# A hybrid mixer and mixture-of-experts layer: the conditioning sums moved to VectorE, the mixer's end, the norm and the router cut into halves and quarters

**Profiler page.** One profiled execution on the slowest core, in us unless ns is written; L12 is line 12 of the kernel. 1 busy time (PEld: TensorE's weight loads), 2 busy tenths in 40 slices (PEclk: granted clock), 3 DMA queues, 4 the chain that ended last, 5 costly groups with the idle time before them and its releaser, 6 DMA issues.

```text
span 1214.6 us, 14433 instructions
## 1 busy us (share of the span) xinstructions
PE 1097.8 (90%) x5111; PEld 450.8 (37%) x5112; DVE 413.1 (34%) x557; ACT 221.3 (18%) x310; POOL 92.5 (8%) x30
## 2 busy tenths in 40 slices
PE   4877998889999999999999999999999999999996
PEld 1765756633333333323322333332323333333332
DVE  0566687633222223222222222222222222222323
ACT  2657733511100100000000000010100010010002
POOL 0146653100000000000000000000000000000000
PEclk9889999789999999999999999999999999999998
DMA  8977764858999999999999999999999997999993
GB/s 338 392 280 254 246 236 157 318 220 316 426 422 424 421 424 423 423 422 424 424 423 424 423 424 422 424 422 424 421 425 421 425 421 287 425 424 422 424 422 138
DMA packets 66952, 456.34 MB, mean 376 GB/s; under 512 B 7670, under 2 KB 8666, under 8 KB 18714
## 3 DMA queue, kind: packets, MB, share of 16 engines
q1 hardware_dynamic: 64416, 453.14, 91.1%
q10 hardware_dynamic: 2522, 3.01, 0.8%
HBM read 455.08 MB, written 1.05 MB: 376 GB/s over the span
## 4 chain that ended last, share of the span: by engine, by line
PE 49%; DMA 31%; DVE 10%; ACT 4%; SPq 4%; issue 2%; DVEq 0%
PE ps L722 22%; DMA late<-in_w_gu 20%; PE ps L748 12%; DMA ring<-in_w_gu 9%; SPq L328 4%; DVE w_lo L1145 3%; PE ps L709 3%; DVE area L1328 2%; DVE area L1325 1%; DVE area L1322 1%; DMA ring<-in_ada_w 1%; PE ps L733 1%; PE ps L507 1%; ACT area L1016 1%; PE ps L508 1%
## 5 line engine op out<-in xcount | busy, mean ns | idle before, releaser
L722 PE MATMUL ps<-ring,area 128*64 128x512 f32 x1848 | 418.0, 597 | 18.7 <-DMA ring<-in_w_gu 15.4
L722 PEld LDWEIGHTS ps<-ring,area 128*64 128x64 f32 x1848 | 128.1, 137 | 298.4 <-issue 239.5
L1351 DVE TENSOR_TENSOR merged<-merged,ps 128x2048 f32<-128x2048 f32 x33 | 75.5, 2288 | 372.2 <-PE ps L709 372.2
L1016 ACT ACTIVATE area<-area 128x512 f32<-128x512 f32 x33 | 20.8, 630 | 566.4 <-DVE area L1322 566.4
L1322 DVE TENSOR_SCALAR area<-ps 128x512 f32<-128x512 f32 x33 | 22.8, 692 | 286.9 <-PE ps L722 286.9
L748 PE MATMUL ps<-late,area 128*64 128x512 f32 x512 | 113.4, 595 | 5.2 <-ACT area L1020 5.2
L1145 DVE TENSOR_TENSOR w_lo<-ring,w_hi 128x1024 fp32r<-128x1024 f32 x42 | 101.8, 2449 | 46.0 <-ACT w_hi L863 45.9
L1082 POOL TENSOR_TENSOR vu<-merged,spread 128x1024 f32<-128x1024 f32 x1 | 2.4, 2359 | 982.0 <-DVE merged L1406 982.0
L722 PE MATMUL ps<-late,area 128*64 128x512 f32 x264 | 63.1, 599 | 9.3 <-DMA late<-in_w_gu 9.3
L709 PE MATMUL ps<-ye,area 64*128 64x512 f32 x272 | 67.6, 615 | 0.7 <-issue 0.7
L748 PE MATMUL ps<-area 128*64 128x512 f32 x272 | 62.1, 598 | 5.6 <-ACT area L1020 5.6
(11 more groups left out here) (219 smaller groups left out, 991.2 us busy)
## 6 DMA issues: line engine op xcount, KB each, us to landing
ring<-in_w_gu SPq DMA_DIRECT2D x224, 1024.0 KB, 24.7
late<-in_w_dn SPq DMA_DIRECT2D x32, 2048.0 KB, 27.6
late<-in_w_gu SPq DMA_DIRECT2D x32, 1024.0 KB, 26.1
area<-in_w_dn SPq DMA_DIRECT2D x32, 1024.0 KB, 25.8
ring<-in_ada_w SPq DMA_DIRECT2D x24, 1024.0 KB, 7.1
const<-in_w_dn SPq DMA_DIRECT2D x16, 1024.0 KB, 26.2
vu<-in_w_dn SPq DMA_DIRECT2D x16, 1024.0 KB, 26.7
ring<-in_w_in SPq DMA_DIRECT2D x14, 1024.0 KB, 8.1
```

Of the source, the lines that this page charges most:

```text
L722: last = mm(o, xg[:, kk % 4, (kk // 4) * CAP:(kk // 4 + 1) * CAP], slot_at(at)[:, c0:c0 + BANK], start=False, stop=(kk == GU_UNITS - 1))
L1351: V.tensor_tensor(yacc[:, :, :], yacc[:, :, :], ps[:, TURN:8, :].rearrange("p (t h) n -> p t (h n)", t=TT), ALU.add)\
```

**Starting point.**

| | us |
|---|---|
| median of 3 runs | 1213.15 |
| the profiled execution | 1216.35 |
| its span, first to last instruction | 1214.6 |
| PE busy | 1097.8 |
| DVE busy | 413.1 |
| ACT busy | 221.3 |
| POOL busy | 92.5 |

**Task.**

```
mod = silu(c) @ ada_w + ada_b                     # ada_w 1024 x 6144, six vectors of 1024
h = rmsnorm(x, pre1_g) * (1 + scale1) + shift1
p = h @ w_in                                      # 1024 x 3584: q, k, v, u, gates
attn = stick_breaking_attention(q, k, v)          # 4 heads x 64, causal
pool = multi_scale_pool(u, pool_w, ...)           # windows 2, 4, 8, 16
merged = sig(g_a) * (attn @ w_br_attn) + sig(g_p) * (pool @ w_br_pool)
x = x + gate1 * rmsnorm(merged @ w_out, post1_g)
h = rmsnorm(x, pre2_g) * (1 + scale2) + shift2
top 4 of 32 experts by h @ router_w + router_b, softmax of the four
y = sum of gate * expert(h): (up + 1) * gate_ * sigmoid(1.702 gate_), clamped, w_gu 1024 x 2048, w_dn 1024 x 1024
x = x + gate2 * rmsnorm(y, post2_g)
```

**Modification.** In the streams: the ring no longer waits for rows_in, b_gu comes once (0.26 MB, on ACT's queue behind the small vectors), and the ada units stand at other places. DVE does weighing and adding of ada1 and ada2 in one instruction per half unit; ACT's `weigh` and POOL's `add` are gone. b_gu is rounded between the head's steps (ACT rounds, DVE subtracts into the next 32 partitions). Copies move from DVE to ACT: vu, mixT and the first spread. Idle products stand behind kk = 5 and 6 of ada0 and four behind its columns. br_pool's last unit ends by quarters, halves of merged are turned as they are ready, and w_out 0 starts behind the first. The norm of y, x1, its turn and the router go by quarters (128 tokens x 512 channels); the router writes four partial sums to four groups of 32 partitions, folded by a product with row_of. One idle product stands behind it, the count behind the rank, base and ends behind the first biases. In the loop the affine step has two halves, gate-and-up waits for each, and the scatter moves from behind kk = 1 to behind kk = 4. The wait for chunks_ready ahead of PE's loop is gone. The diff, cut to its core:

```diff
-POOL_ADA = [(f"ada{j}", k) for j in (1, 2) for k in range(DB)]
+SUM_ADA = [(f"ada{j}", k) for j in (1, 2) for k in range(DB)]
-for _i, _unit in enumerate(_weights):
-    MIX_UNITS += [_unit] + POOL_ADA[_i:_i + 1]
+ADA_BEHIND = {("w_in", 3): 1, ("w_in", 4): 1, ("w_in", 6): 1, ("w_in", 7): 1, ("w_in", 9): 1, ("w_in", 10): 1,
+              ("w_in", 12): 1, ("w_in", 13): 3, ("br_attn", 0): 2, ("br_pool", 0): 2, ("br_pool", 1): 2}
...
-            sp.wait_ge(rows_in, 16 * len(ROWS))
...
# PE
+                    if kk in (DB - 3, DB - 2):
+                        keep_busy(1, 7)
...
             ada_cols(0, 5)
+            keep_busy(4, 7)
...
             in_block(6)
+            pe.wait_ge(s["attnT_ready"], 1)
+            ada_summed(1, 4)
...
             last.then_inc(s["pool_done"], 1)
+            ada_cols(1, 4)
             pe.wait_ge(s["attnT_ready"], 1)
-            ada_summed(1, 4)
...
             pe.wait_ge(act_lo_ready, 5)
+            pe.wait_ge(s["mod_ready"], 2)
             for i in range(3):
                 project_split("br_pool", i, 4, PB)
+            turn_merged(0)
             pe.wait_ge(s["brA_ready"], 4)
-            ada_cols(1, 0)
-            ada_summed(2, 1)
...
+            pe.wait_ge(act_lo_ready, 6)
             project_split("w_out", 0, 0, DB)
+            turn_merged(1)
+            pe.wait_ge(act_lo_ready, 7)
+            project_split("w_out", 1, 0, DB)
+            ada_summed(2, 6)
+            pe.wait_ge(act_lo_ready, 8)
+            spread_over(1, 4)
+            project_split("w_out", 2, 0, DB)
             pe.wait_ge(act_lo_ready, 9)
+            ada_cols(2, 7)
...
+            for n, (t, h) in enumerate(quarters):
...
+                for g in range(4):
+                    last = mm(ps[32 * g:32 * g + 32, 4 + t, 0:P], rw_sb[:, 4 * h + g, :],
+                              h2T[:, 4 * h + g, t * P:(t + 1) * P], start=(h == 0), stop=(h == 1))
+            for t in range(TT):
+                pe.wait_ge(s["partial_ready"], t + 1)
+                last = mm(ps[:, 0, t * EXPERTS:(t + 1) * EXPERTS], partial[:, t, :], k("row_of")[:, 0:EXPERTS],
+                          start=True, stop=True)
-            keep_busy(2)
+            keep_busy(1, GATHER)
...
-                    if kk == 1:
+                    if kk == 4:
                         scatter(g)
...
# ACT
+                A(vu[:, t, (n - 1) * BANK:n * BANK], ps[:, 2 * (n - 1) + t, :], ACT.Copy).then_inc(s["vu_ready"], 1)
...
# DVE
+                    for h in range(2):
+                        at = slice(h * D, (h + 1) * D)
+                        total, new, by = ada_sum[1 + n // DB][:, at], slot_of(u)[:, at], cact[:, n % DB, 0:1]
...
+                            ins = V.scalar_tensor_tensor(out=total, in0=new, scalar=by, in1=total, op0=ALU.mult,
+                                                         op1=ALU.add)
...
+            split_lo(*range(4, 8))
+            ada(0)
+            split_lo(8, 9)
+            ada(1)
+            split_lo(*range(10, 14))
+            ada(2)
+            split_lo(14, 15)
+            ada(3)
...
+            split_lo(*range(16, 20))
+            ada(4)
+            split_lo(20, 21)
+            ada(5)
+            split_lo(*range(22, 26))
+            ada(6)
+            split_lo(26, 27)
+            ada(7)
+            split_lo(28, 29)
+            mod_rows(1, 4)
+            ada(8, 9)
+            split_lo(30)
+            ada(10, 11)
             dve.wait_ge(s["pool_done"], 1)
...
             act_lo_from(5, poolT, 0, PB)
+            mod_cols(1, 4)
+            factor(1, 2 * DB, "post1_g", 0.0).then_inc(s["mod_ready"], 1)
+            ada(12, 13)
             split_lo(31)
...
+            split_lo(32)
+            ada(14)
+            split_lo(33)
+            ada(15)
+            split_lo(34)
...
+            gated(0, 0)
+            gated(1, 0)
+            gated(0, 1)
+            merged_lo(0)
+            gated(1, 1)
+            split_lo(35)
+            merged_lo(1)
```

More of the change, by code:

```diff
@@ L453, in ada_cols, with keep_busy @@
                 last.then_inc(s["modcol_done"], 1)
-            def keep_busy(products):
+            def keep_busy(products, bank):
                 for _ in range(products):
-                    mm(ps[:, GATHER, :], ident, x_sb[:, 0, 0:BANK], start=True, stop=True)
+                    mm(ps[:, bank, :], ident, x_sb[:, 0, 0:BANK], start=True, stop=True)
             def spread_over(n, bank):
@@ L854, in _, with round_bias, split_hi @@
             A(csig[:, :], col("c"), ACT.Sigmoid).then_inc(s["csig_ready"], 1)
-            def split_hi(*which, weighing=True):
+            def round_bias(part):
+                act.wait_ge(bgu_in if part == 0 else bgu_rest, 16 if part == 0 else part)
+                at = slice(EXPERTS * part, EXPERTS * (part + 1))
+                A(bgu_parts[at], bgu_sb[at, :], ACT.Copy).then_inc(bgu_rounded, 1)
+            for part in range(3):
+                round_bias(part)
+            def split_hi(*which):
                 for p in which:
@@ L941, in _ @@
             split_hi(27)
+            act.wait_ge(s["mix_done"], 1)
+            A(mixT, ps[:, 5:8, :].rearrange("p k (b t) -> p (k b) t", t=SEQ), ACT.Copy).then_inc(s["mixT_ready"], 1)
             late_loads()
@@ new lines, in _ @@
+            A(spread[:, :].rearrange("p (h n) -> p h n", h=2), ps[:, 4:6, :], ACT.Copy).then_inc(s["spread_ready"], 1)
+            split_hi(40, 41)
+            load_table(ACT.Sqrt)
+            for t in range(TT):
+                for h in range(2):
+                    branch_done(act, s["y_done"], "w_out", 3, t, h)
+                    square_half(ps[:, 2 * t + h, :], 2 * t + h, "y_squared")
+                    if (t, h) == (1, 0):
+                        root(2, 2)
+                squared(2 * t + 1, "y_squared", 2 * t + 2)
@@ new lines, in _ @@
+            root(3, 3)
+            for t in range(TT):
+                for h in range(2):
+                    act.wait_ge(s["x1_ready"], 2 * t + h + 1)
+                    square_half(x_sb[:, t, h * BANK:(h + 1) * BANK], 4 + 2 * t + h, "x1_squared")
+                squared(5 + 2 * t, "x1_squared", 2 * t + 2)
+                if t == 0:
+                    act.wait_ge(s["x2_turned"], 1)
+                    A(h2T[:, 0:4, 0:P], x2T_ps[:, 0, 0:4, :], ACT.Copy).then_inc(s["h2b_ready"], 1)
+                root(4 + t, 4 + t)
@@ L1254, in _, with half_of @@
[L1254 to L1261 removed]
+            def half_of(tile, t, h):
+                return tile[:, t, h * BANK:(h + 1) * BANK]
```

392 lines of the change are left out of this document (186 added, 206 removed).

**After the run.** Faster: a run takes 1.5% less time than it did.

The changed kernel takes 1195.68 us (median of four runs, 1194.74 to 1197.07) beside 1213.86 us for the kernel before on the same chip (four runs, 1211.47 to 1215.08). The ratio is 0.9849, 95% interval 0.983 to 0.9869: 18.2 us faster, where 25.3 were forecast. 1188.0 was the forecast, taken off a median of 1213.15, and 1195.68 lies inside the range of 1174 to 1204.

What follows compares the result with a forecast made beforehand. The expert loop was taken as bound by the weight stream, so only an earlier start helps: 19.8 - 11.8 + 8.2 + 6.6 + 2.0 + 0.5 = 25.3 us off 1213.15 gives 1188, range 1174 to 1204.

Steps and rivals of the forecast that it cites:

- (a) head: Start to block 0: ring loads issued right behind x instead of from 7.28 us on; gain 2.7 us (2 to 3.3).
- (b) block 0's clock: Block 0: idle products in PE's gap make 26 slow products fast; gain 2.4 us, or a loss of 3.
- (c), (d) blocks 1 to 6: Blocks 1 to 6: no POOL sums gains 17.0 us; DVE's new work loses 2.3 behind softplus.
- branch stage: Before br_pool: DVE, held by br_pool's second load, does sums and poolT late; PE idles 9 us; loss 11.8 (3 to 14).
- br_pool to the last w_out product: br_pool through w_out: a 10.0 us gap shrinks to about 4.1, waits of 3.2 go, hand-overs cost 0.9; gain 8.2 us.
- y to the logits: Norm of y to router by quarters: 15.6 us becomes 9.0; gain 6.6 us (4 to 8).
- logits to the loop: Router to expert loop: one idle product fewer, count behind rank, no chunk-list wait, half an affine step; gain 2.0 us.
- packet estimate: Head: a small packet waits 0.3 us behind a big one of 6.8 KB, so the rows of constants land by 9 us.
- rival R4: Head: small rows come late among the ring's packets and PE waits; at 34 us, 1208; chance 0.05 shared with another rival.
- Idle products at ada_w: Head, behind kk = 5 and 6: they lie in gaps of some 1.4 us between units; cost nothing, at worst 0.4 us.
- Rival R2: Before br_pool: the forecast stall isn't there, up to 11.8 us more gained, 1176 to 1180; chance 0.17.
- check on the stream: Loop start: the last 9 MB of prefetch are in by 233 us, so a still earlier loop would win nothing more.

Runs made afterwards that it cites:

- branch_order: Changed kernel with DVE's sums of units 8 to 11 together and part 30's low half moved behind poolT: 1188.79 us.
- head_three: Changed kernel with three ring loads issued at once and a wait for the small rows ahead of the fourth: 1196.57 us.
- mid_warm: Changed kernel with two idle products in front of the merge's turn, behind its wait for the branch outputs: 1192.49 us.
- no_idle: Changed kernel without the idle products that the change put in front of block 0 (two beside ada_w, one call behind): 1198.65 us.
- all_less: all_four without the two idle products beside ada_w's last units; the four behind ada_w stay: 1182.99 us.
- pool_beside: Changed kernel with 28 sums of 128x1024 added on POOL over a spare tensor, two behind each of DVE's units: 1208.45 us.
- branch_later: branch_order with the sums of units 14 and 15 also moved later, so parts 32 to 34 have no sum between them: 1186.12 us.
- tail_warm: Changed kernel with more idle products: two calls for one behind the router, one behind the chunk list's products, one behind the gathered tokens' first turn: 1192.07 us.
- softplus_order: Changed kernel with ACT rounding part 16 ahead of softplus's logarithms and DVE subtracting it with no sum in front: 1192.64 us.
- all_four: Changed kernel with the edits of branch_later, softplus_order, mid_warm and tail_warm together: 1181.17 us.
- head_wait: Changed kernel with one line put back: the ring's first load waits for the small rows: 1197.30 us.

**Why the forecast held and where its sum was wrong.**

By the spans, in the order of the prediction (a gain is positive):

| step | forecast | measured |
|---|---|---|
| (a) head, to block 0's first product | 2.7 | 0.0 (36.91 to 36.94) |
| (b) block 0's clock | 2.4 | 2.6 (14.2 to 11.6 us) |
| (c), (d) blocks 1 to 6 | 14.7 | 15.2 (97.9 to 82.7 us) |
| T, the sixth block's end (the sum so far) | 19.8 | 17.8 (149.0 to 131.2) |
| branch stage to br_pool's first product, with the slow products behind | -11.8 | -9.0 |
| br_pool to the last w_out product | 8.2 | 4.0 |
| y to the logits | 6.6 | 7.5 (15.6 to 8.1 us) |
| logits to the loop | 2.0 | 1.0 (15.8 to 14.85 us) |
| loop | 0.5 | 0.4 (959.6 to 959.2 us) |
| sum | 25.3 | 21.7 |

The misses are 8.0 us in one direction and 4.4 in the other. That the sum comes within 3.7 us of the spans is in part luck.

**Head: the step failed.** The ring's loads did start at 1.71 us. The prediction let "the ada0 products still follow the landing of each unit", and priced only the gap in the stream. It missed two links. The rows took 7.77 us to land beside x and the ring, until 12.0 us and not "by 9 us". And PE's first product over ada_w needs x turned, which needs the rows: it came at 18.3 us instead of 14.5. The ring has seven slots for the eight units of ada0, so the eighth load can only be issued once unit 0 is used: 20.20 us instead of 16.02. It landed in 9.47 us instead of 13.60, as less was queued in front, and came in at 29.67 us against 29.61. The chain of the kernel before had this last load in it; what released it was there to be read. The 25 us of full DMA engines moved other units forward that nobody was waiting for. That this link is what held the end of ada_w is read from the two traces. In branch_order's execution, with the same head, the rows came 1.6 us earlier (10.41), the load was issued 1.9 us earlier (18.27) and landed 0.7 us earlier (28.98), block 0 as much (36.25): the link is there, but a load issued earlier also waits longer in the full queue. No time shows it: in head_three, where the load was issued at 18.2 us, the slow clock took more than the 2 us back.

The packet estimate failed with it: a small packet behind one big one at 0.3 us gave 9 us; the trace gave 12.0, 4.7 us later than before. The rows were not late enough to move the end (rival R4), since ada0's landing covers them.
By the prediction's estimate from the Trainium skill's rule of typically 9 to 17 descriptors to a packet (DMA: Bandwidth & Descriptors, Queues, rings and completion order) they would have come 20 us late or more; what was measured lies between the two, nearer the estimate from the trace's packet size.

**Idle products at ada_w, "nothing, at worst 0.4".** Right for the profiled execution. In mid_warm's, block 0 starts 1.7 us later. The bound counted the idle products at the slow clock, but not ada_w's own products, which take 1.94 us there instead of 1.06. Without the idle products it was no better (no_idle, and all_less by 1.8 us with overlapping intervals).

**Block 0** came out as worked: 2.6 us for 2.4, and no_idle takes it back.

**POOL's sums.** The largest term was right in size, and pool_beside shows its cause at work. On the chain of the kernel before, five stretched subtractions between 57.96 and 110.9 us take 17.0 us more than 1.23 each. ACT's weighing (L875), which the change removed too and the prediction put at nothing, stands on the same chain with 4.2 us; no run takes the two apart. The one stall forecast behind softplus was forecast at 2.3 us and measured at 2.3. What the sum left out is that in some executions (branch_order, branch_later, tail_warm, mid_warm) the granted clock is 0.93 from 75 to 100 us, behind that wait, and in the changed kernel's profiled one it is 1.00. In softplus_order the wait is 0.4 us, and the clock is 1.00 there, as in all_four and all_less, which have the same edit.

**Branch stage.** The mechanism was right in its order: br_pool's load, the sums, poolT. br_pool started at T + 25.0 for T + 27.2. The wait was 7.5 us for the 9 forecast, the nine slow products behind it some 1.8 us. The size was off by 2.2 us in the start: br_pool's second load was issued at T + 6.0 for T + 8.4, since its first two parts were ready at T + 1.6 for T + 2.7, and the sums of DVE's first two units took 3.7 us and not 5.0 (unit 8's is a plain product, two of 0.7 us). Rival R2 (no stall) is what branch_order was made for, and 7.2 us of the 9.0 came back.

**br_pool to w_out: the step failed twice.** First, a row was read for another. The prediction took 184.98, the start of DVE's gating, for br_pool's last product, and so a gap of 10.0 us. PE's own rows in the kernel before show the last product 1.9 us later, and what lay in the gap:
```profile
186.63 0.40 PE L424 MATMUL ps<-w_hi,act_lo 128*128 128x512 f32 x1
186.86 0.95 PE L452 MATMUL ps<-const,modrow 128*128 128x4 f32 x8
187.74 1.07 PE L443 MATMUL ps<-hT,const 128*32 128x512 f32 x8
190.46 1.97 PE L618 MATMUL ps<-const,merged 128*128 128x128 f32 x16 [1.65 <-DVE merged L1211]
194.96 0.47 PE L422 MATMUL ps<-w_hi,act_hi 128*128 128x512 f32 x1 [2.53 <-DVE act_lo L1151]
```
So the gap was 8.1 us (186.86 to 194.96) and is now 4.4 (174.47 to 178.87): 3.7 gained, not 5.9. Second, what left the gap did not vanish. The second half of the turns (0.8 us, at 186.80) and the sum of ada2 (L447, 1.0 us, at 193.77) now stand between w_out's products, and the prediction had no term for that. Third, the slow clock behind the gap, for which the prediction had no term either. Now w_out's first 12 products ran at 1.2 GHz, which costs 2.4 us by mid_warm. But before it had eight slow ones too, the first of them
```profile
196.46 0.63 PE L422 MATMUL ps<-w_hi,act_hi 128*128 128x512 f32 x1
```
with starts 0.43 us apart until 199.82, some 1.6 us. So the clock's share in the difference is 0.8 us. In all, br_pool itself takes 3.6 us less (its waits for w_lo are gone; the slow products behind the 7.5 us are counted in the row above), the gap 3.7 less, and w_out from its first product to its last 3.3 more: 0.8 for the clock, 1.8 for the turns and the sum, 0.2 for a wait and 0.5 that nothing here takes apart. That makes the 4.0 measured.

**y to the loop.** y to the logits was 0.9 better than forecast, the logits to the loop 1.0 worse. From the logits to the gather's first product it is 5.1 us for 6.4, a gain of 1.3 for the 1.7 forecast. From there to the loop it is 9.7 us for 9.4, a loss of 0.3 where 0.3 was to be won; PE now waits 1.57 us for DVE ahead of the turn at L699, where before it had no such wait. Which of the two small terms was mis-sized is not taken apart. The removed idle product is not the cause, as far as the traces show. With two of them the kernel before was as slow at this place:
```profile
240.00:250.00 10.00, 9.28 (x32) 3.93 (x30) 5.42 (x31) 4.29 (x6) 0.00 (x0) 0.50 0.75 315
...
245.58 3.68 PE ps L676 x8
```
The gather took 3.68 us in both. So the slow clock of this passage was there to be read, and the prediction had no term for winning it back: tail_warm wins 4.5 us, where the forecast had seen 2.0 for the whole passage.

**The check on the stream** ("a still earlier loop would win nothing more") was wrong. It took 25.7 us for the last 9 MB, read from a stretch where the loads shared the queues with others, and the loop's first release as the moment when all must be in. The loop reads its units in order; all_four's starts at 222.32 and the end follows with more than all of it. The stream had over 10 us left. In the changed kernel's first chunks it even stands nearly still, from 258 us on,
```profile
258.00:267.00 9.00, 9.00 (x44) 3.12 (x42) 0.24 (x1) 0.60 (x1) 0.00 (x0) 1.00 0.21 60
```
with PE busy for 9.00 of 9 us and the DMA share at 0.21: there PE is the bound.

**What to carry to other kernels.**

Where a load is moved forward, follow the last load of its group back to what releases its slot: a ring shorter than the group turns an early start into nothing. Where a wait of some microseconds stays in front of many products on PE, write the slow clock down as a term of the sum, and look whether the kernel before already pays it at that place: then it is no loss of the change, but something still to be won. Work that is moved out of a gap must be priced where it goes. In a queue that runs in order, put work whose operand has yet to land behind what is ready and wanted; here that alone was worth 7 us, where the whole change had won 18.

**What the runs showed that was not expected.**

- GpSimd's instructions hold a subtraction on VectorE for up to their own length: 5.6 us beside instructions of 4.6, 2.9 beside ones of 2.4 (pool_beside). In the changed kernel the longest is 2.1, and it too stands beside GpSimd instructions, the causal masks from 84.56 us on; alone it is 1.23.
- Small transfers on another queue took 6.8 to 7.8 us from issue to landing beside x and seven loads of 1 MB, 6.8 beside x and three, 4.3 beside x alone (head_wait: issued at 3.52, in at 7.8).
- The same instructions at the head ran at a granted clock of 1.00 in one profiled execution and near half of it around 25 us in another, and block 0 started between 36.25 and 38.62 us. One profile of so short a stretch doesn't price an edit of 1 us.
- Idle products help or hurt by where they stand: four behind ada_w save block 0's clock, but at the slow clock take 6.11 us instead of 3.68 and delay it by up to 2 us (all_less, which lacks the two ahead of them; 1.8 us by the medians).
